# Strassen pairs without GpSimd: VectorE makes the blocks' low halves, and the multiple of x is added in the output units from fp32 rows

### Which function is being tuned?

```python
sub = (sigmoid(mg_pool) * b_pool + sigmoid(mg_attn) * b_attn) @ w_out
r = DN_ALPHA * x + sub + sigmoid(x @ ple_gate) * (p_i @ ple_proj)
return layer_norm(r, ln_g, ln_b), ...
```

### What was edited?

VectorE makes what GpSimd made in this part: the low halves of the combinations of x, of the weight blocks, and of all eight rows of `MR`. Its program for a duo is reordered around them, and the take-over of product 6 moves to the start of the next duo's program. GpSimd goes on from the last slab before the duos to the first slab of the output units. The gate duos no longer add ALPHA times x; ScalarE stores all eight fp32 rows of x at the start of a layer and loads them after duo 7 to where x's halves were (`XF`), and VectorE adds them to `RR` in the output units, two rows before the first unit's result and six behind it. `XQ` and its loads go.

```diff
-                low_combination(l, 2)                     # GpSimd
-                for d in range(DUOS):
-                    for o in range(7):
-                        operand_low(l, d, o)
...
-                for s in range(B_J + 1, NS):
+                for s in range(B_J, NS):
                     split(l, s)
...
+                act.wait_ge(xl_ready, XREADY * l + 6)     # ScalarE
+                for m in range(KD):
+                    act.dma_start(SPILL_X[m], MR[:, m, :]).then_inc(x_out, 16)
...
+                for m in range(KD):
+                    act.dma_start(XF[:, m, :], SPILL_X[m]).then_inc(x_in[2 if m < 2 else 3], 16)
...
+                def low_block(p):                         # VectorE
+                    if p < 7 * DUOS:
+                        d, o = divmod(p, 7)
+                        slot, q = piece_of(l, B_S + d, o)
+                        dve.wait_ge(block_high, 7 * (DUOS * l + d) + o + 1)
+                        v.tensor_tensor(WL[:, slot, :], weight_block(d, FROM[o]), f(WH[:, slot, :]), ALU.subtract
+                                        ).then_inc(w_split[slot], 1)
+                def low_row(m):
+                    dve.wait_ge(mh_done, KD * l + m + 1)
+                    v.tensor_tensor(ML[:, m, :], MR[:, m, :], f(MH[:, m, :]), ALU.subtract).then_inc(ml_done, 1)
...
                     dst = RR[:, k, where] if d == DUOS - 1 else row
-                    if j < 2 and where is RIGHT:
-                        v.scalar_tensor_tensor(out=dst, in0=XQ[:, b, :], scalar=ALPHA, in1=row, ...)
-                        return
-                    own(v.scalar_tensor_tensor(out=row, in0=f(XH[:, k, where]), scalar=ALPHA, in1=row, ...))
-                    v.scalar_tensor_tensor(out=dst, in0=f(XL[:, k, where]), scalar=ALPHA, in1=row, ...)
+                    v.tensor_tensor(dst, row, PRJ[:, b, where], ALU.mult).then_inc(i_done, 1)
...
                 for d in range(DUOS):
+                    if d == 0:
+                        product_row(7)
+                    else:
+                        evacuate(d - 1, 6, 1, 1, 5)
+                    low_block(7 * d + 3)
+                    if d > 0:
+                        block_sum(d, 3)
+                        rest(d - 1, 2)
                     block_sum(d, 4)
+                    low_block(7 * d + 4)
                     if d > 0:
-                        rest(d - 1, 2)
                         rest(d - 1, 3)
+                    low_block(7 * d + 5)
+                    low_block(7 * d + 6)
                     if d < DUOS - 1:
-                        for n in (1, 2, 3):
-                            block_sum(d + 1, n)
+                        block_sum(d + 1, 1)
+                    evacuate(d, 3, 1, 1, 1)
+                    evacuate(d, 1, 2, 1, 2)
+                    low_block(7 * d + 7)
+                    evacuate(d, 4, 3, 2, 3)
+                    low_block(7 * d + 8)
                     rest(d, 0)
+                    if d in (DUOS - 3, DUOS - 2):
+                        low_row(d - DUOS + 3)
+                    evacuate(d, 5, 2, 2, 4)
+                    low_block(7 * d + 9)
+                    if d < DUOS - 1:
+                        block_sum(d + 1, 2)
+                    else:
+                        low_row(2)
+                        low_row(3)
                     rest(d, 1)
+                evacuate(DUOS - 1, 6, 1, 1, 5)
                 for m in range(4, KD):
+                    low_row(m)
...
+                def with_x(m):
+                    dve.wait_ge(x_in[2 if m < 2 else 3], (32 if m < 2 else 96) * (l + 1) + 16)
+                    own(v.scalar_tensor_tensor(out=RR[:, m, :], in0=XF[:, m, :], scalar=ALPHA, in1=RR[:, m, :],
+                                               op0=ALU.mult, op1=ALU.add))
+                with_x(0)
+                with_x(1)
                 for m in range(KD - 2):
                     products(dve, l, B_J + m)
...
+                    if m == 0:
+                        for n in range(2, KD):
+                            with_x(n)
```

More of the change, by code:

```diff
@@ L242, in build @@
         PUST = at("PUST", 32 * ROW, [P, 2, T])
-        XQ = at("XQ", 15 * ROW, [P, 2, HT2])
+        XF = nc.alloc_sbuf_tensor_at("XF", [P, KD, T], F32, offset=X_AT)
         SUMA, SUMB = at("SUMA", SMALL, [P, PAD + SEQ]), at("SUMB", 10 * ROW, [P, PAD + SEQ])
@@ L253, in build @@
         D2 = at("D2", 34 * ROW, [P, WIDTHS[0]])
-        GB, BB = (nc.alloc_sbuf_tensor_at(n, [P, D_MODEL], F32, offset=X_AT + 4096 * j) for j, n in enumerate(("GB", "BB")))
-        YT = nc.alloc_sbuf_tensor_at("YT", [P, TT, D_MODEL], F32, offset=X_AT + 8192)
+        GB, BB = (nc.alloc_sbuf_tensor_at(n, [P, D_MODEL], F32, offset=X_AT + 2 * KD * ROW - 4096 * (j + 1)) for j, n in enumerate(("GB", "BB")))
+        YT = nc.alloc_sbuf_tensor_at("YT", [P, TT, D_MODEL], F32, offset=X_AT)
         SPILL_V = nc.dram_tensor("spill_v", (SEQ, 2 * N_HEADS * V_DIM), F32, kind="Internal").ap()
@@ L260, in build @@
         SPILL_R = nc.dram_tensor("spill_r", (KD, P, T), F32, kind="Internal").ap()
-        SPILL_X = nc.dram_tensor("spill_x", (KD // 2, P, HT2), F32, kind="Internal").ap()
+        SPILL_X = nc.dram_tensor("spill_x", (KD, P, T), F32, kind="Internal").ap()
         PS = ctx.enter_context(nc.psum_tensor("PS", [P, 8, 512], F32))
@@ L337, in build @@
         prj_out, prj_in = ([sem(n + "0"), sem(n + "1")] for n in ("prj_out", "prj_in"))
-        ml_tail, ple_in, plh_done, pll_done, mh_done, ml_done, i_done = (
-            sem(n) for n in ("ml_tail", "ple_in", "plh_done", "pll_done", "mh_done", "ml_done", "i_done"))
+        ple_in, plh_done, pll_done, mh_done, ml_done, i_done = (
+            sem(n) for n in ("ple_in", "plh_done", "pll_done", "mh_done", "ml_done", "i_done"))
         ln_tr, mv_done, sd_done, rs_done, hn_done, ht_ready, y_out = (
@@ L347, in build @@
         rows_out, up_out = [sem("rows_out0"), sem("rows_out1")], [sem("up_out0"), sem("up_out1")]
-        xq_out, r_in, t_done = sem("xq_out"), sem("r_in"), sem("t_done")
+        x_out, r_in, t_done = sem("x_out"), sem("r_in"), sem("t_done")
         spare, pool_done, sg_ready = sem("spare"), sem("pool_done"), sem("sg_ready")
@@ L478, in _ @@
                 sp.wait_ge(xl_ready, XREADY * l + 6)
-                sp.dma_start(SPILL_X.rearrange("k p t -> p k t"), MR[:, 0:KD // 2, RIGHT]).then_inc(xq_out, 16)
                 sp.dma_start(TAB[:], table).then_inc(tabuk_in, 16)
@@ L578, in split @@
                                        ALU.subtract).then_inc(w_split[slot], 1)
[L580 to L598, removed]
             def gain(t):
@@ L652, in _ @@
                     split(l, B_A + u)
[L653 to L656, removed]
-                low_combination(l, 2)
-                for d in range(DUOS):
-                    for o in range(7):
-                        operand_low(l, d, o)
[L661 to L668, removed]
-                for s in range(B_J + 1, NS):
+                for s in range(B_J, NS):
                     split(l, s)
@@ L713, in unit @@
                     for k in range(tiles * j, tiles * (j + 1)):
[L714 to L717, removed]
+                        if split_rows:
+                            pe.wait_ge(ml_done, KD * l + k + 1)
                         at = slice((k - tiles * j) * P, (k - tiles * j + 1) * P)
@@ L1290, in gate @@
                     products(act, l, B_G + m)
-                    if m == 0:
-                        act.wait_ge(xq_out, 16 * l + 16)
                     nc.scalar.activation(thirds(OT[:, m, :]), bank_set(m % 2), ACT.Sigmoid).then_inc(sg_ready, 1)
@@ L1306, in _ @@
                 latent(*LATENTS[4])
+                act.wait_ge(x_out, 128 * l + 128)
                 high(0)
@@ L1562, in refill @@
                     act.dma_start(PRJ[:, b, :], src[m]).then_inc(prj_in[b], 16)
-                    if GATES <= d < GATES + 2:
-                        act.dma_start(XQ[:, b, :], SPILL_X[m]).then_inc(prj_in[b], 16)
                 def cast(p):
@@ L1607, in _ @@
                     if d > 0:
+                        store(d - 1, 1)
                         store(d - 1, 2)
@@ L1626, in _ @@
                     sigmoid(3, 2)
-                    store(d, 0)
                     cast(7 * d + 5 + LEAD)
@@ L1637, in _ @@
                     sigmoid(2, 3)
-                    store(d, 1)
                     cast(7 * d + 6 + LEAD)
+                    store(d, 0)
                     if final:
@@ L2132, in block_sum, with low_combination @@
                     v.tensor_tensor(weight_block(d, to), weight_block(d, a), weight_block(d, b), op).then_inc(block_sums, 1)
+                def low_combination(n):
+                    high, low, full = ((T1H[:], T1L[:], T1F[:]), (T2H[:], T2L[:], T2F[:]), (T3H[:], T3L[:], T3F[:]),
+                                       (XH[:, 0:4, RIGHT], XL[:, 0:4, RIGHT], XLF[:, 0:4, RIGHT]))[n - 1]
+                    dve.wait_ge(hx_ready, XREADY * l + 6 + (1, 2, 4, 3)[n - 1])
```

(60 more changed lines are left out.)

### Where does the old version spend its time?

How to read it: one execution, slowest core, us unless ns; L and a number is a source line. 1 busy time by engine, 2 the same in 40 slices (tenths; PEclk the granted TensorE clock), 3 DMA queues, 4 the chain that set the end, 5 groups by cost and what they waited for, 6 DMA issues and landing times.

```text
span 1976.6 us, 32085 instructions
## 1 busy us (share of the span) xinstructions
PE 1863.9 (94%) x12727; PEld 1754.7 (89%) x12727; DVE 1125.1 (57%) x1720; ACT 674.9 (34%) x1183; POOL 848.7 (43%) x735
## 2 busy tenths in 40 slices
PE   6999999999999999989989999999999999998895
PEld 5898889898799999889989979989888999998895
DVE  4354566664176347777454546666623852678717
ACT  6223444443122323331262335444411332333202
POOL 2242443342137654556254333343412576445634
PEclk9999999999999999999999999999999999999997
DMA  5213221054813433441141141122474144333322
GB/s 217 97 45 118 86 66 63 27 182 139 284 31 110 155 101 115 140 161 59 33 156 54 43 171 40 50 66 68 147 247 168 43 161 144 100 112 124 135 65 90
DMA packets 106769, 218.10 MB, mean 110 GB/s; under 512 B 13334, under 2 KB 37190, under 8 KB 105964
## 3 DMA queue, kind: packets, MB, share of 16 engines
q1 hardware_dynamic: 74496, 137.54, 21.5%
q10 hardware_dynamic: 32124, 78.51, 11.0%
HBM read 167.10 MB, written 49.36 MB: 110 GB/s over the span
## 4 chain that ended last, share of the span: by engine, by line
PE 70%; DVE 12%; ACT 6%; issue 5%; POOL 4%; DMA 1%; ACTq 1%; DVEq 0%; SPq 0%; POOLq 0%; PEld 0%
PE PS L721 31%; PE PS L752 14%; PE PS L863 5%; PE PS L791 4%; PE PS L697 4%; DVE MX L1942 3%; PE PS L848 2%; DVE PTL L1930 2%; ACT PB L1413 2%; PE PS L813 2%; ACT PTH L1206 1%; PE PS L883 1%; PE PS L824 1%; DMA RAW<-in_wstream 1%; POOL OGL L650 1%
## 5 line engine op out<-in xcount | busy, mean ns | idle before, releaser
L575 POOL CAST WH<-RAW 128x512 fp32r<-128x512 f32 (+2 forms) x224 | 177.1, 791 | 582.5 <-DMA RAW<-in_wstream 582.2
L577 POOL TENSOR_TENSOR WL<-RAW,WH 128x512 fp32r<-128x512 f32 (+2 forms) x224 | 300.5, 1342 | 18.1
L622 POOL TENSOR_SCALAR PB<-PB,RC 128x128 f32<-128x128 f32 (+7 forms) x128 | 95.9, 749 | 309.8 <-DVE RC L1924 309.8
L584 POOL TENSOR_TENSOR WL<-BLK,WH 128x512 fp32r<-128x512 f32 x80 | 115.1, 1439 | 93.6 <-ACT WH L1206 93.6
L1413 ACT ACTIVATE PB<-PS,NB 128x128 f32<-128x128 f32 (+7 forms) x128 | 94.9, 742 | 158.4 <-DVE NB L1943 158.2
L791 PE MATMUL PS<-XH,WH 128*128 128x344 f32 x384 | 126.4, 329 | 2.7 <-DVE QRAW L1895 1.8
L791 PE MATMUL PS<-XH,WL 128*128 128x344 f32 x384 | 122.6, 319 | 0.0
L791 PE MATMUL PS<-XL,WH 128*128 128x344 f32 x384 | 122.6, 319 | 0.0
L752 PE MATMUL PS<-XH,WH 128*128 128x258 f32 x512 | 106.3, 290 | 16.4 <-issue 15.4
L721 PE MATMUL PS<-XH,WH 128*128 128x344 f32 x528 | 115.7, 327 | 1.9 <-ACT SGB L1455 1.2
L721 PE MATMUL PS<-XL,WH 128*128 128x344 f32 x528 | 112.7, 322 | 0.0
(11 more groups left out here) (339 smaller groups left out, 5215.4 us busy)
## 6 DMA issues: line engine op xcount, KB each, us to landing
RAW<-in_wstream SPq DMA_DIRECT2D x172, 256.0 KB, 2.7
PAGES<-in_pages SPq DMA_DIRECT2D x128, 320.0 KB, 5.0
BLK<-in_wstream SPq DMA_DIRECT2D x64, 256.0 KB, 3.6
spill_p<-PST ACTq DMA_DIRECT2D x16, 516.0 KB, 2.9
spill_g<-FST ACTq DMA_DIRECT2D x48, 172.0 KB, 1.9
MR<-spill_g ACTq DMA_DIRECT2D x16, 516.0 KB, 4.6
spill_u<-PUST ACTq DMA_DIRECT2D x16, 516.0 KB, 3.1
PRJ<-spill_u ACTq DMA_DIRECT2D x16, 516.0 KB, 3.5
```

The costliest lines, as they stand in the source:

```text
L575: pool.tensor_copy(WH[:, slot, 0:size], RAW[:, slot, 0:size]).then_inc(cast_done, 1)
L577: pool.tensor_tensor(WL[:, slot, 0:size], RAW[:, slot, 0:size], f(WH[:, slot, 0:size]), ALU.subtract).then_inc(w_split[slot], 1)
L584: pool.tensor_tensor(WL[:, slot, :], weight_block(d, FROM[o]), f(WH[:, slot, :]), ALU.subtract).then_inc(w_split[slot], 1)
```

### How fast was the old version?

| | value |
|---|---|
| median of 3 runs | 1983.72 us (1982.53 to 1987.02) |
| the profiled execution's own time | 1978.4 us |
| its span in the trace | 1976.6 us |
| TensorE matmuls (PE) busy | 1863.9 us, 94% |
| TensorE weight loads (PEld) busy | 1754.7 us, 89% |
| VectorE (DVE) busy | 1125.1 us, 57% |
| GpSimd (POOL) busy | 848.7 us, 43% |
| ScalarE (ACT) busy | 674.9 us, 34% |
| chain that ended last: PE / DVE / ACT / issue / POOL | 70% / 12% / 6% / 5% / 4% |

### What happened to the run time?

Faster: a run takes 1.6% less time than it did.

| | before | changed |
|---|---|---|
| median | 1983.47 us (1982.53 to 1987.02, 4 runs) | 1953.30 us (1946.14 to 1955.07, 4 runs) |
| ratio, from all runs of both | 1 | 0.9838, 95% interval 0.9811 to 0.9865 (the quotient of the two medians is 0.985) |
| the profiled execution's own time / its span | 1978.4 / 1976.6 us | 1955.07 / 1953.3 us |
| first layer, first matmul of the pairs to first matmul of the output units | 709.6 to 889.8: 180.2 us | 712.5 to 876.5: 164.0 us |
| the same stretch of the second layer | 1673.3 to 1851.4: 178.1 us | 1664.8 to 1828.8: 164.0 us |

What follows compares the result with a forecast made beforehand. TensorE was taken to bound the stage; some 15.5 us saved in the first layer and about as much in the second, together 31, less 1 to 3 us for x's loads and stores, about 28 less: 1956 us, range 1947 to 1971.

Steps and rivals of the forecast that it cites:

- a quiet GpSimd: In the pairs, with GpSimd idle, every VectorE instruction of 512 or 516 elements was costed at about 0.69 us.
- VectorE is late because its rests are long and because GpSimd works beside it: Last three pairs and handover: long gate rests and GpSimd delay VectorE; one add takes 695 ns at best, 1678 at median.
- In the first five pairs nothing is to be had: First five pairs of a layer: TensorE runs at its own pace, 20.47 us each, about 0.3 us between; no gain.
- some 15.5 us: First layer, pairs and handover: expected saving from stops, lowered clock and handover; the second layer about as much, together 31.
- stops 7.1: First layer's pairs: TensorE's stops, given as 1.0 + 3.7 + 2.4 us, were to be saved.
- lowered clock 3.0: First layer: 3.0 us to be saved from the lowered clock in two pairs.
- handover to the output units 5.9: End of the first layer's pairs: about 5.9 us to be saved; TensorE waited 5.1 us for GpSimd's weight split.
- VectorE at about 0.69 us an instruction, 14 to 17 us in a pair, and always ahead of TensorE: Pairs: 14 to 17 of 20.5 us; take-overs end a microsecond or more early, low blocks several products ahead.
- The rival, VectorE in strict order behind ScalarE's casts at 1995 us: Pairs: VectorE falls behind TensorE, 1.5 us lost in each of 16, lower clock after stops; near 1,995 us; slower 0.08.
- The stores and loads of x may cost 1 to 3 us: Whole kernel: the 4.2 MB loads and stores of x may add 1 to 3 us.

### Why was the prediction right, and where its reasons were wrong?

The forecast was 1956 us; measured were 1953.3 us. The place of the gain and its total were right. That the total was so close is in part luck: two terms of the sum were off by nearly 3 us a layer in opposite directions. And one remedy that the forecast counted on, a quiet GpSimd, was not needed.

**The main cause.** Before, VectorE was late for one thing: taking product 4 of a Strassen pair (seven products of 24 matmuls) out of PSUM, whose bank TensorE needs again for product 6. Between the take-over of product 3 and that one stood three sums of the next pair's weight blocks and a "rest", the last step on a finished part, which in the second four pairs has the multiple of x in it. In the pair ahead of the longest stop this path took 9.3 us where two products cover some 5.8, and 3.3 us of the 9.3 were its instructions drawn out beside GpSimd's; the stop was 3.67 us. The change shortens the path: with it, product 4's take-over ends 1.7 to 2.0 us before product 6 starts in the first layer. With the multiple of x moved to the output units, the three sums put behind that take-over, and the low halves left on GpSimd, the kernel took 1949.5 us, 0.9850 of the kernel before, and a stage (first matmul of the pairs to first of the output units) took 164.3 us a layer; the whole change has 0.9838 and 164.0 us. The x move alone saved 20.8 us of the two stages, the later block sums alone 18.1, both 29.8, the whole change 30.2.

**"VectorE is late because its rests are long and because GpSimd works beside it."** Both halves are in the trace of the kernel before, but the reason is incomplete: it names neither the block sums on the path nor the one take-over that TensorE waits for. Nor did GpSimd have to go: beyond the two moves, taking its work away brought 0.4 us (30.2 against 29.8). With the path short, the contention is still there (a mean of 1,066 ns for VectorE's instructions of 512 or 516 SBUF elements, 1,076 ns before) and costs no time. With the path long it made most of each stop (3.3 of 3.67 us in that pair, 2.0 of 2.39 us in the next); that a quiet GpSimd alone would have ended most of the loss is an estimate from the trace, and no run shows it. In the changed program the quiet is needed: with 45 subtractions of no use on GpSimd in each layer it took 2010.8 us, 57 us more than without. The change gives VectorE 64 more instructions a layer for the low halves; the kernel with the two moves, which leaves them on GpSimd, needs no quiet.

**"In the first five pairs nothing is to be had."** Wrong, and small: the first four took 20.7 to 20.9 us from start to start, the fifth 21.5, and all take 20.25 us now. The stop of about 0.3 us in each of the first four was the same late take-over, at the edge.

**The sum, "some 15.5 us" for the first layer: stops 7.1, lowered clock 3.0, handover to the output units 5.9.** These terms add up to 16.0. Measured were 16.1 us, but otherwise divided: the pairs became 13.0 us shorter (175.1 to 162.1), 8.4 us of it stops, with those of the first four pairs, and the rest the lowered clock and the slower restart behind each stop (168 matmuls took 20.47 us behind a stop of 0.3 us, and take 20.25 without one); the wait at the handover became only 3.2 us shorter (5.1 to 1.9). The second layer gave 14.1 us, 10.9 in the pairs and 3.2 at the handover. The handover was over-rated because its wait for GpSimd's weight split was put down to that split's place behind the low rows in GpSimd's program. With the x move alone, and that place as it was, the wait was 2.1 us: 3.0 us of it had been lateness passed on by VectorE and ScalarE. What is left in the changed kernel, 1.9 us, ends on a weight load that lands 6.84 us after its issue.

**VectorE at about 0.69 us an instruction, 14 to 17 us in a pair, and always ahead of TensorE.** Right. The mean was 689 ns over 254 instructions in the pairs of both layers, and VectorE was busy 111.8 of the 162.1 us of the first layer's pairs, 14.0 us in each pair's 20.25. In the first layer the low halves were ready 3.1 to 8.8 us before their product: one to three products ahead, where the forecast had several.

**The rival, VectorE in strict order behind ScalarE's casts at 1995 us.** It did not come. VectorE waits for casts, but TensorE never waits for VectorE in the pairs. How near it was shows with the multiple of x left in the pairs: there VectorE and ScalarE wait for each other, TensorE stops for up to 2.8 us at a time in the last three pairs of a layer, and only 12.2 us of the stages are saved.

**"The stores and loads of x may cost 1 to 3 us."** No run shows such a cost: the two kernels with x moved and the low halves on GpSimd (block sums as before, and later) reached the first pair at 708.2 and 707.1 us, the kernel before at 709.6 us.

### What carries over to other kernels?

An engine that is behind its consumer is best read in its own timeline, between the last time that it waited for that consumer and the instruction that the consumer waits for. What stands there and need not can be moved: here that ended every stop, at no cost in time, with the contention left as it was. The mean length of the engine's instructions does not tell this: it was 1,076 ns in a kernel that stopped TensorE and 1,066 ns in one that did not. Contention counts where it falls on that path. Where a change does several things at once, a table of its parts, each alone and together, shows which of them the gain would have come without.

### What did the runs show of the hardware?

VectorE waits out the GpSimd instruction that it meets. Alone, an operation on 512 or 516 elements with both inputs in SBUF took 0.69 us. In the two stages of the kernel before there are 198 of them; 84 took 0.79 to 2.79 us, and all 84 ended 0.54 to 0.56 us after the end of a GpSimd instruction that was running when they started or started with them (worked out from the trace). None of the other 114 started beside a running one. So what one of them loses depends on what is left of GpSimd's instruction: up to 1.2 us beside a low half of 128x512 (1.28 us at least), 2.1 us beside a low row of 128x1032 that took 2.87 us. The Trainium skill, "SBUF — State Buffer", section "Who interferes with whom", says that a VectorE instruction with two SBUF inputs contends with a GpSimd instruction that reads SBUF, and that the ports they share are locked, not divided; the trace agrees, with 0.55 us in all 84. The same section says that a VectorE instruction with at most one SBUF input, outside the modes that use both ports, is free of it: the trace agrees, since the 80 take-overs, with one input in PSUM, stayed between 681 and 698 ns in the kernel before, 21 of them started beside a running GpSimd instruction.

The granted clock can differ where the code does not. The profiled execution of the changed kernel was only 23.3 us shorter in span than that of the kernel before, though the stages were 30.2 us shorter. In the part of the pooling branch that the change does not touch, around 585 us of the first layer, TensorE ran at half the clock, after 10 us at the full clock in which TensorE was busy throughout; the kernel before lost only a part of its clock there (length of the stretch, busy us of PE, PEld, DVE, ACT and POOL with their instructions, granted clock, DMA share, GB/s; the changed kernel):

```profile
580.00:590.00 10.00, 10.00 (x44) 9.85 (x44) 7.03 (x15) 3.22 (x4) 3.44 (x4) 0.50 0.12 32
590.00:600.00 10.00, 10.00 (x55) 10.00 (x54) 8.64 (x11) 1.41 (x2) 1.31 (x2) 0.82 0.10 28
```

and the kernel before:

```profile
580.00:590.00 10.00, 8.71 (x56) 8.43 (x56) 8.65 (x15) 4.38 (x5) 4.91 (x4) 0.84 0.12 32
590.00:600.00 10.00, 10.00 (x65) 10.00 (x64) 7.11 (x11) 0.76 (x2) 1.92 (x2) 0.99 0.09 28
```

The same happened in the second layer; comparing the start times of the same matmuls, the two places cost the changed kernel 3.3 and 5.9 us against the kernel before. The kernel with nothing but the block sums moved shows it too (46 matmuls in the 11 us from 577 us, at a granted clock of 0.50). The half clock is the lower, 1.2 GHz, of the two levels that the Trainium skill gives in "TensorE: Matmul & The Clock Gate", section "What's actually happening". Why it fell there in some executions was not tried. A difference between two profiles is therefore best taken from the stage, not from the span.

A weight load of 256 KB, 2.7 us at the median, took 6.84 us where loads and stores kept the DMA engines wholly busy; the last output stretch of the pairs shows it (the changed kernel):

```profile
866.00:874.50 8.50, 8.50 (x71) 8.36 (x70) 6.07 (x8) 4.94 (x7) 1.51 (x2) 1.00 1.00 388
```
